# State-space loop: two scans per tile with zero decay at segment heads, the result kept in PSUM, rotation sums inside TensorE, row-tiled input matmuls

## Time and profile before

| | us |
|---|---|
| median of 3 runs | 2125.39 (2125.15 to 2126.65) |
| the profiled execution | 2125.94 |
| its span | 2124.1 |
| PE busy | 2010.8 (95%) |
| DVE busy | 1240.7 (58%) |
| ACT busy | 883.5 (42%) |
| POOL busy | 160.5 (8%) |
| chain of waits, by engine | PE 86%, DVE 10%, others 4% |

### The profile page before, as it was taken

How to read it: one execution, slowest core, us unless ns; L and a number is a source line. 1 busy time by engine, 2 the same in 40 slices (tenths; PEclk the granted TensorE clock), 3 DMA queues, 4 the chain that set the end, 5 groups by cost and what they waited for, 6 DMA issues and landing times.

```text
span 2124.1 us, 35935 instructions
## 1 busy us (share of the span) xinstructions
PE 2010.8 (95%) x14828; PEld 1912.2 (90%) x14828; DVE 1240.7 (58%) x1264; ACT 883.5 (42%) x1043; POOL 160.5 (8%) x91
## 2 busy tenths in 40 slices
PE   6575797999999999999999999999999999999999
PEld 5575797999999999999998888998989989899897
DVE  5989874545555454545576666754555555555554
ACT  4251353333434343333454545553434444443443
POOL 2837400000000000000000110000000000000000
PEclk9797898999999999999999999999999999999999
DMA  6111157555555555555555233555655666666554
GB/s 181 62 44 36 40 180 160 187 177 172 177 177 174 176 175 173 178 175 174 178 168 167 90 110 110 183 177 167 187 189 185 183 190 187 189 186 190 186 184 156
DMA packets 188785, 338.71 MB, mean 159 GB/s; under 512 B 23048, under 2 KB 27352, under 8 KB 188312
## 3 DMA queue, kind: packets, MB, share of 16 engines
q1 hardware_dynamic: 171136, 331.52, 49.8%
q10 hardware_dynamic: 17384, 4.77, 1.5%
q0 software_dynamic: 128, 0.34, 0.1%
HBM read 334.11 MB, written 2.14 MB: 158 GB/s over the span
## 4 chain that ended last, share of the span: by engine, by line
PE 86%; DVE 10%; issue 1%; ACT 1%; ACTq 1%; DMA 1%; SPq 0%; DVEq 0%
PE acc L257 65%; PE acc L394 17%; DVE wlo L241 2%; DVE z L1335 1%; ACTq L954 1%; DVE tb L1352 1%; PE acc L728 1%; PE acc L755 1%; PE acc L759 1%; DVE hg_lo L289 1%; DMA ms<-in_meta_tokens 1%; DVE rot L1326 0%; DVE z L1329 0%; PE acc L628 0%; DVE rot L1332 0%
## 5 line engine op out<-in xcount | busy, mean ns | idle before, releaser
L241 DVE TENSOR_TENSOR wlo<-raw,whi 128x1024 fp32r<-128x1024 f32 x624 | 769.8, 1239 | 684.5 <-ACT whi L236 684.3
L236 ACT ACTIVATE whi<-raw 128x1024 fp32r<-128x1024 f32 x624 | 658.7, 1058 | 1057.8 <-PE acc L257 830.2
L257 PE MATMUL acc<-hg_hi,whi 128*128 128x256 f32 (+1 forms) x2496 | 719.2, 288 | 44.4 <-DVE wlo L241 40.0
L257 PE MATMUL acc<-hg_hi,wlo 128*128 128x256 f32 (+1 forms) x2496 | 715.5, 287 | 0.0
L257 PE MATMUL acc<-hg_lo,whi 128*128 128x256 f32 (+1 forms) x2496 | 713.2, 286 | 0.0
L257 PEld LDWEIGHTS acc<-hg_hi,whi 128*128 128x128 f32 x2496 | 476.4, 191 | 49.9 <-DVE wlo L241 28.4
L257 PEld LDWEIGHTS acc<-hg_lo,whi 128*128 128x128 f32 x2496 | 474.3, 190 | 0.5
L257 PEld LDWEIGHTS acc<-hg_hi,wlo 128*128 128x128 f32 x2496 | 474.2, 190 | 0.0
L257 PE MATMUL acc<-a_hi,whi 128*128 128x272 f32 x1152 | 331.2, 287 | 1.5 <-DVE a_lo L1398 1.5
L257 PE MATMUL acc<-a_hi,wlo 128*128 128x272 f32 x1152 | 332.5, 289 | 0.0
L257 PE MATMUL acc<-a_lo,whi 128*128 128x272 f32 x1152 | 330.8, 287 | 0.0
(11 more groups left out here) (241 smaller groups left out, 1629.0 us busy)
## 6 DMA issues: line engine op xcount, KB each, us to landing
raw<-in_mlp_w SPq DMA_DIRECT2D x512, 512.0 KB, 3.8
raw<-in_attn_w_qkv SPq DMA_DIRECT2D x40, 512.0 KB, 3.6
raw<-in_attn_w_o SPq DMA_DIRECT2D x32, 512.0 KB, 4.5
raw<-in_s_w_in SPq DMA_DIRECT2D x16, 512.0 KB, 3.4
raw<-in_s_w_out SPq DMA_DIRECT2D x16, 512.0 KB, 4.2
raw<-in_s_w_glu SPq DMA_DIRECT2D x8, 512.0 KB, 3.4
xs<-in_x SPq DMA_DIRECT2D x2, 1024.0 KB, 7.8
bias_w<-bias_by_distance ACTq DMA_DIRECT2D x2, 1024.0 KB, 14.3
```

Source lines behind the costliest of these rows:

```text
L236: nc.scalar.activation(whi[:, k, :, :], raw[:, k, :, :], ACT.Copy).then_inc(sem("hi_split"), 1)
L241: nc.vector.tensor_tensor(wlo[:, k, :, :], raw[:, k, :, :], whi[:, k, :, :], ALU.subtract).then_inc(sem("lo_split"), 1)
L257: m = nc.tensor.matmul(o, w[:, k, t, 128 * n:128 * n + 128], xx[:, kt + t, cols], start=first and t == 0 and j == 0 and not (packed and n ...
```

```diff
+    BY_CHUNK = [[1, 2], [2, CHUNKS]]
+    BOTH = [[0, 2], [1, 4 * CHUNKS]]
+
+    def twice(table, i):
+
+        return view(table[:, 4 * i:4 * i + 4, :], BOTH)
+
+    def by_pair(t):
+
+        if not isinstance(t, bass.AP):
+            t = t[:, :, :]
+        return t.rearrange("p k (a c) -> p k a c", a=4)
+
...
+        ghb = acc[:, 7, 0:L].rearrange("p (r c) -> p r c", r=2)
...
-        um = [at(HG + 17408 + 4352, "um0", [128, 4, L]), at(HG + 26112 + 4352, "um1", [128, 4, L])]
+        decay = [at(HG + 26112 + 4352 + 2176 * k, f"decay{k}", [128, 4 * CHUNKS]) for k in range(2)]
+        dg = at(HG + 17408 + 4352, "dg", [128, CT, 128])
...
+        def y_of(i):
+
+            return acc[:, 4 + i % 2, 0:L].rearrange("p (r c) -> p r c", r=2)
...
             def responses():
 
+                pe.wait_ge(sem("dg_ready"), 1)
                 for power in range(2):
                     for i in range(CT):
+                        o = acc[:, 4 + 2 * power + i // 4, 128 * (i % 4):128 * (i % 4) + 128]
+                        if power == 0:
+                            nc.tensor.matmul(o, ident, dg[:, i, :], start=True, stop=False)
                         for part in range(2):
-                            m = nc.tensor.matmul(acc[:, 4 + 2 * power + i // 4, 128 * (i % 4):128 * (i % 4) + 128],
-                                                 bp[:, power, part, 128 * i:128 * i + 128], cc[:, part, i, :],
-                                                 start=part == 0, stop=part == 1)
+                            m = nc.tensor.matmul(o, bp[:, power, part, 128 * i:128 * i + 128], cc[:, part, i, :],
+                                                 start=power == 1 and part == 0, stop=part == 1)
                 m.then_inc(sem("kd_tr"), 1)
 
             def s5_in(i):
 
-                pe.wait_ge(sem("um_ready"), i + 1)
+                pe.wait_ge(sem("group_out"), i // 4 + 1)
                 if i == 0:
                     pe.wait_ge(sem("wb_ready"), 4)
                 else:
@@ -625,8 +645,9 @@
                 for part in range(2):
                     for r in range(2):
                         for a in range(4):
+                            rows = slice(32 * a, 32 * a + 32)
                             m = nc.tensor.matmul(acc[:, a, CHUNKS * part:CHUNKS * (part + 1)],
-                                                 wb[:, i, 1 - r, part, :], um[i % 2][:, a, r::2],
+                                                 wb[rows, i, 1 - r, part, :], u[rows, i, r::2],
                                                  start=part == 0 and r == 0, stop=r == 1,
                                                  skip_group_check=True)
                 m.then_inc(sem("v_ready"), 1)
@@ -636,44 +657,40 @@
                 if i == 0:
                     pe.wait_ge(sem("kd_ready"), 1)
                 if i >= 2:
-                    pe.wait_ge(sem("y_read"), i - 1)
+                    pe.wait_ge(sem("gh_ready"), i - 1)
                 for r, power, s in ((0, 0, 0), (1, 1, 0), (1, 0, 1)):
                     nc.tensor.matmul(acc[:, bank, CHUNKS * r:CHUNKS * (r + 1)], kd[:, power, i, :],
                                      u[:, i, s::2], start=r == 0, stop=False, skip_group_check=True)
                 if i == 0:
                     pe.wait_ge(sem("ca2_ready"), 1)
-                pe.wait_ge(sem("x_ready"), i + 1)
+                pe.wait_ge(sem("zs_ready"), i + 1)
+                pe.wait_ge(*((sem("zc_ready"), i + 1) if i < CT - 1 else (sem("zc_last"), 1)))
                 for r in range(2):
-                    for part in range(2):
+                    for part, zz, k in ((0, zc, 0), (1, zc, 1), (1, zs, 0), (0, zs, 1)):
                         for a in range(4):
                             m = nc.tensor.matmul(
                                 acc[32 * a:32 * a + 32, bank, CHUNKS * r + 1:CHUNKS * (r + 1)],
-                                ca[:, r, part, i, 32 * a:32 * a + 32], st[i % 2][:, a, part, 0:CHUNKS - 1],
-                                start=False, stop=part == 1, skip_group_check=True)
+                                ca[:, r, part, i, 32 * a:32 * a + 32], zz[i % 2][:, k, CHUNKS * a:CHUNKS * (a + 1) - 1],
+                                start=False, stop=zz is zs and k == 1, skip_group_check=True)
                 m.then_inc(sem("y_ready"), 1)
 
             def glu_half(j):
                 pe.wait_ge(sem("g_ready"), 2 * j + 2)
                 mm_half(pe, H_GLU + j, None, G_GLU % 2, g_hi, g_lo, 2 * j, ALLT, j == 0, j == 3)
 
-            for step in range(CT + 2):
-                if step < CT:
-                    s5_in(step)
-                if step == 0:
-                    responses()
-
-                if step == CT:
-                    pe.wait_ge(sem("v_read"), CT)
-                    glu_half(0)
-                    glu_half(1)
-                if step == CT + 1:
-                    glu_half(2)
-                if step >= 2:
-                    s5_out(step - 2)
-            glu_half(3)
-
-
-            pe.wait_ge(sem("y_read"), CT)
+            s5_in(0)
+            responses()
+            for i in range(CT - 1):
+                s5_in(i + 1)
+                s5_out(i)
+            pe.wait_ge(sem("v_read"), CT)
+            glu_half(0)
+            s5_out(CT - 1)
+            for j in range(1, 4):
+                glu_half(j)
+
+
+            pe.wait_ge(sem("g_ready"), CT)
...
-            def mask_u(i):
+            def decays(i):
+
                 if i == 0:
                     act.wait_ge(sem("half_used"), H_IN + 16)
-                act.wait_ge(sem("group_out"), i // 4 + 1)
+                    act.wait_ge(sem("decay_zero"), 1)
+                    act.wait_ge(sem("square_ready"), 1)
                 if i >= 2:
-                    act.wait_ge(sem("v_ready"), i - 1)
+                    act.wait_ge(sem("scan_ready"), i - 1)
                 for a in range(4):
-                    op = nc.scalar.activation(um[i % 2][:, a, :], u[:, i, :], ACT.Copy,
-                                              scale=mask32[:, 32 * a:32 * a + 1])
-                op.then_inc(sem("um_ready"), 1)
+                    op = nc.scalar.activation(decay[i % 2][:, CHUNKS * a + 1:CHUNKS * (a + 1)], view(ones[:, 0:1], [[0, CHUNKS - 1]]), ACT.Copy,
+                                              scale=prm[:, MAGT, 4 * i + a:4 * i + a + 1])
+                op.then_inc(sem("decay_ready"), 1)
 
...
             chunk_angles(0)
-            mask_u(0)
-            mask_u(1)
+            decays(0)
             chunk_angles(1)
-            mask_u(2)
+            decays(1)
             for j in range(12, 16):
                 split_hi(act, j + RING)
-            mask_u(3)
             for i in range(CT):
-                act.wait_ge(sem("y_read"), i + 1)
-                if i:
-                    act.wait_ge(sem("th_ready"), i)
-                nc.scalar.activation(tb[:, :], yb[:, i % 2, :], ACT.Square,
-                                     scale=math.sqrt(0.044715)).then_inc(sem("ysq_ready"), 1)
+                act.wait_ge(sem("y_ready"), i + 1)
+                nc.scalar.activation(tb[:, :, :], y_of(i), ACT.Square, scale=math.sqrt(0.044715)).then_inc(sem("ysq_ready"), 1)
                 act.wait_ge(sem("t_made"), i + 1)
-                if i:
-                    act.wait_ge(sem("gh_ready"), i)
-                nc.scalar.activation(thb[:, :], tb[:, :], ACT.Tanh, scale=math.sqrt(2 / math.pi)).then_inc(sem("th_ready"), 1)
-                if i + 4 < CT:
-                    mask_u(i + 4)
+                nc.scalar.activation(thb[:, :, :], tb[:, :, :], ACT.Tanh, scale=math.sqrt(2 / math.pi)).then_inc(sem("th_ready"), 1)
+                if i + 2 < CT:
+                    decays(i + 2)
                 act.wait_ge(sem("gh_ready"), i + 1)
-                nc.scalar.activation(g_hi[:, i, :], ghb[:, i % 2, :], ACT.Copy, scale=0.5).then_inc(sem("g_hi_ready"), 1)
+                nc.scalar.activation(view(g_hi[:, i, :], BY_CHUNK), ghb, ACT.Copy, scale=0.5).then_inc(sem("g_hi_ready"), 1)
...
-            for i in range(CT):
-
-                pool.wait_ge(sem("scan_ready"), i + 1)
-                if i == 0:
-                    pool.wait_ge(sem("kd_tr"), 1)
-                    pool.wait_ge(sem("angle_ready"), 2)
+            pool.wait_ge(sem("half_used"), H_IN + 16)
+            for k in range(2):
+                op = nc.gpsimd.memset(decay[k][:, 0::CHUNKS], 0.0)
+            op.then_inc(sem("decay_zero"), 1)
+            tt(dg[:, :, :], view(ident, [[0, CT], [1, 128]]), view(vecs[:, V_D:V_D + CT], [[1, CT], [0, 128]]),
+               ALU.mult).then_inc(sem("dg_ready"), 1)
+
+            for i in range(CT - 1):
+                pool.wait_ge(sem("zs_ready"), i + 1)
                 if i >= 2:
                     pool.wait_ge(sem("y_ready"), i - 1)
-                if i:
-                    pool.wait_ge(sem("x_ready"), i)
-                if i == 2:
-                    pool.wait_ge(sem("angle_ready"), 3)
```

(97 more changed lines are left out.)

## The result

| | before | after |
|---|---|---|
| median, us | 2126.02 (2125.15 to 2127.01, 4 runs) | 2095.72 (2094.66 to 2097.71, 4 runs) |
| ratio | | 0.9863, 95% interval 0.9851 to 0.9875 |
| span of the profiled execution | 2124.1 | 2093.3 |
| PE, DVE, ACT, POOL busy | 2010.8, 1240.7, 883.5, 160.5 | 1995.1, 1217.8, 879.8, 112.2 |

The change makes the kernel 30 us faster, 1.4%. The forecast was 2103.5 (2097 to 2113), so the direction was right and the size too small.

What follows compares the result with a forecast made beforehand. VectorE, held up by GpSimd, was taken to bound the state-space loop. Intervals save 19 to 20 us, the tail about 4, the start about 1, less two to three: net 22, so 2103.5 us (2097 to 2113).

Steps and rivals of the forecast that it cites:

- A late tile on VectorE falls from 12.25 to 9.1 us, one with a split to 10.4.: State-space loop: VectorE's late tile takes 9.1 us, 3.1 less; tiles with a weight split 10.4 instead of 13.4 to 15.6.
- The loop up to tile 7 saves 20 to 21 us.: State-space loop: the intervals between tiles save 19 to 20 us, the start about 1.
- With GpSimd idle, g_lo takes 1.0.: Loop's end: VectorE's low part of the gelu result takes 1.0 us with GpSimd idle, instead of 2.17.
- Row tiles overlap; TensorE stays off the path.: Loop, TensorE: input matmuls fall from 5.70 to about 1.5 us per tile; even at 5.7 the loop allows some 10.5.
- The scans gain little.: Loop, VectorE: two scans of 544 take about 2.4 us, eight of 136 took 2.77; cost mostly per element.
- "about 4" saved after the last scan: Tail: two GpSimd sums gone and the last cosine product on VectorE save about 4 us.
- "two to three" given back: Two to three us lost: more GLU product behind the last tile, and a lower clock.
- The clock will be lower in the loop and costs extra.: Loop: TensorE's clock, 0.76 before, falls with less TensorE work; part of the two to three us given back.

## Why the kernel got faster, and why the prediction was too small

The forecast was 2103.5 us (2097 to 2113) from 2125.4; measured were 2095.72 against 2126.02.

**The main cause of the 30 us is that GpSimd no longer holds up VectorE in the state-space loop.** The change does it in two ways: GpSimd keeps one product of its two products and two sums per tile, and the operations of VectorE that run beside it read PSUM. Of the 30.8 us between the two traces 17.7 lie in the seven intervals between the tiles' first rotations. A late tile (one of the last, without a weight split) fell from 12.25 to 8.62 us. Its two held steps, the low part of the gelu result (g_lo) and the cubic (tb), filled 4.7 us before (222.17 to 226.91) and 0.7 after (205.62 to 206.32). That is 4.0 us less, more than the 3.6 that the tile gained: the sine products gave 1.3 back, and the y addition and the scans won 0.9 together with smaller pieces. Of the rest, 2.9 us came ahead of the loop, from the row-tiled input matmuls; 6.8 in the tail, from TensorE's order and GpSimd's shorter turn back; and 3.4 in code that was not changed.

Undoing parts bears this out. With the four GpSimd operations put back alone the kernel took 2114.44 us (ratio to before 0.9951, against 0.9863 for the whole change); with y and the gelu result put back into SBUF alone, 2109.30 (0.9929); with both, 2121.82 (0.9989). So without these two parts about 0.1% of the 1.4% is left, though two long scans, row-tiled input matmuls and the new order on TensorE are still in. Putting GpSimd's operations back costs more than holds: 10.5 us of that kernel's 20.4 lay in the intervals, 6.8 in the tail, where the last outputs wait for GpSimd's sums.

The mechanism shows in single instructions: the same low-part operation took 0.43 us with an operand in PSUM and 2.59 with both in SBUF, ending with GpSimd's 2.47 us product. The Trainium skill, page "SBUF — State Buffer", section "SBUF: two separate sides", describes an exclusive lock: of a VectorE operation with two SBUF inputs and a GpSimd operation that reads SBUF, the one that starts first holds the shared ports for its whole instruction, and the other waits. The traces agree: 2.59 us against 0.43.

Step by step, each step of the prediction and what was measured:

- *A late tile on VectorE falls from 12.25 to 9.1 us, one with a split to 10.4.* Right in mechanism, somewhat high: 8.62 and 9.75. The low part, cubic and gelu were put at 1.3 us and took 1.04; the two scans were put at 2.4 and took 2.47.
- *The loop up to tile 7 saves 20 to 21 us.* 20.6, but the match is in part luck, since two errors cancel. The start gave 2.9 instead of 1, since row tiling ended tile 0's inputs 2.9 us earlier, and the intervals gave 17.7 instead of 19 to 20. The first two intervals even grew, from 10.94 to 12.51 and from 10.77 to 13.00 us; the other five gave 21.5. In the first, VectorE now makes its sine products behind a wait for TensorE; in the second, the cosine table's multiply-and-add took 3.79 us instead of 1.85 beside GpSimd's product. Nor is such a landmark exact: with only TensorE's order at the end changed, the kernel before came to tile 7 3.7 us later, in code that was the same.
- *With GpSimd idle, g_lo takes 1.0.* A misreading: at 241.28 GpSimd was still adding (until 241.97), and with it really idle the same operation took 0.44 in the kernel before (at 250.31).
- *Row tiles overlap; TensorE stays off the path.* Right: 1.25 us for 32 input matmuls at the start, where it was 4.10, and 1.65 in a late tile (put at 1.5). The 64 output matmuls were put at 2.3 us; on the chain of the tail they took 3.83 for tile 6, in a stretch with a mean granted clock of 0.73, and 1.98 for tile 7. With all 128 rows multiplied again (and no mask) the kernel took 2099.33 us; 2.4 us of the loss stood ahead of tile 0 and only 1.2 in the seven intervals. The page "TensorEngine Tiling (Array Packing)" of the Trainium skill, "Key Properties", says that different tiles load and multiply in parallel; the trace agrees, with 1.25 us against 4.10.
- *The scans gain little.* Right: eight scans of 136 put back in place of the two took 0.30 us more a tile, and that kernel 2097.05 us.
- **The step that failed is the tail: "about 4" saved after the last scan, "two to three" given back.** From tile 7's first rotation to the end of the GLU product it was 40.7 us before and 34.0 after, a net gain of 6.8 (40.74 less 33.96) instead of 1 to 2. Up to the point from which TensorE does nothing but GLU halves, 11.2 us were saved (23.9 to 12.7), and 4.4 were given back for two halves more. The forecast counted only the last tile's turn back and put the new order on TensorE at nothing. But the kernel before held the last tile's outputs behind a GLU half that waited for tile 5's low part until 242.28, and then TensorE paused 3.4 us for the last gelu. With those outputs alone moved ahead of that half, the kernel before took 2117.96 us (0.9967), and its tail 36.0 us. This is not quite the order of the changed kernel, which puts them one half further ahead, and the two parts do not add up: with that order kept and GpSimd's whole turn back put back, the tail was 40.7 us again. How the 6.8 us divide between the order and the turn back is therefore not settled. With the tail at its measured size the sum would have been about 2098 us (an estimate: 2103.5 less the 5.3 that were missing), inside the range; the 3.4 us below carried the measured time out of it.
- *The clock will be lower in the loop and costs extra.* In the loop it was a little lower, as forecast: a mean granted clock of 0.79 from the first to the last rotation (134.3 to 206.3 us), against 0.81 before (137.2 to 227.0). It cost nothing there, as TensorE isn't what binds. In the tail it went the other way. TensorE was busy without a pause from 208.42 on, and the seven halves from 219.02 ran at a mean clock of 1.00, 3.04 us each; in the kernel before, the five halves behind the pause of 3.4 us had 0.90 and 3.37. Where GpSimd did the whole turn back, TensorE waited 3.1 us ahead of the last outputs, and the seven halves right behind them took 22.8 us at 0.93.

What stays open: 27.4 of the 30.8 us between the two profiles lie ahead of the last residual sum of the output product. The unchanged rest took 1806.6 us before and 1803.2 after, but in the six other kernels it took 1802.5 to 1806.2, without relation to their loops: 1802.5 in the one with both parts undone. These 3.4 us are not shown to come from the change. Nor is it settled why moving the last outputs in the kernel before gained 6 to 7 us where its trace, that of the slowest of its runs, shows 4.7.

## What to carry to other kernels

Before counting instructions, look which VectorE instructions with two SBUF operands end together with a GpSimd one. Such a hold can be had back by moving GpSimd's work beside operations that read PSUM, or by leaving the result in PSUM: here the two held steps of a late tile fell from 4.7 to 0.7 us. Undo such parts together as well as singly: they cover each other. At a seam between a loop bound by one engine and a product bound by TensorE, follow TensorE's program order by itself: an item that waits there delays what is behind it, and here a pause of 3.4 us was followed by five halves at a mean granted clock of 0.90 instead of 1.00.

## What the runs showed of the hardware that was not expected

The hold is seen in both directions. In the changed kernel, GpSimd's cosine product took 2.50 us beside PSUM readers and 3.41 where VectorE's weight split (two SBUF operands, 1.22 us) had begun just ahead of it:

```profile
187.26 1.22 DVE L258 TENSOR_TENSOR wlo<-raw,whi 128x1024 fp32r<-128x1024 f32 x1
187.42 3.41 POOL L1120 TENSOR_TENSOR zc<-z,cosb 128x1088 f32<-128x1088 f32 x1 [6.34 <-DVE zs L1358]
```

A VectorE operation with a single SBUF operand was held too: the cosine table's multiply-and-add over 128x3264 took 1.85 us before and 3.79 after (156.00 to 159.79), where it met such a product (154.69 to 158.08). In the kernel before it went first, and GpSimd's product beside it and a weight split took 5.16 us (from 156.06) instead of 2.62. And splitting a scan cost little here: eight scans of 136 took 2.77 us where two of 544 took 2.47, so six scans more, with the same elements, cost 0.05 us each.
